# One score product per head over up to 512 key columns, in a two-layer mixer and expert kernel

**Profiler page.** One profiled execution on the slowest core, in us unless ns is written; L12 is line 12 of the kernel. 1 busy time (PEld: TensorE's weight loads), 2 busy tenths in 40 slices (PEclk: granted clock), 3 DMA queues, 4 the chain that ended last, 5 costly groups with the idle time before them and its releaser, 6 DMA issues.

```text
span 2546.9 us, 37561 instructions
## 1 busy us (share of the span) xinstructions
PE 2301.7 (90%) x14585; PEld 1765.2 (69%) x14585; DVE 1641.2 (64%) x1927; ACT 1205.8 (47%) x1348; POOL 283.7 (11%) x246
## 2 busy tenths in 40 slices
PE   3998899999769999999959988999995999999997
PEld 1777779899546666666647777898994666666664
DVE  1345545534768889888942465454355888988885
ACT  3223323312257777777732232233122677777773
POOL 1012000001121111110011020000012101111101
PEclk8999999999879999999969999999996999999998
DMA  9351110105589999999944410111154999999995
GB/s 333 133 172 63 53 59 34 59 34 182 206 301 365 374 373 373 373 379 375 366 148 166 168 67 20 59 34 59 53 198 167 337 372 373 373 374 376 378 377 184
DMA packets 271390, 566.10 MB, mean 222 GB/s; under 512 B 10568, under 2 KB 12680, under 8 KB 271216
## 3 DMA queue, kind: packets, MB, share of 16 engines
q1 hardware_dynamic: 254848, 509.64, 55.5%
q0 software_dynamic: 14512, 48.05, 6.4%
q10 hardware_dynamic: 1904, 6.62, 0.7%
HBM read 542.71 MB, written 24.18 MB: 223 GB/s over the span
## 4 chain that ended last, share of the span: by engine, by line
PE 83%; DVE 5%; DMA 4%; issue 4%; ACT 3%; DVEq 0%; POOL 0%; SPq 0%; ACTq 0%; POOLq 0%
PE ps L1069 39%; PE ps L770 26%; PE ps L918 6%; PE ps L852 3%; PE ps L894 2%; DMA ring<-in_w_down 2%; PE ps L877 1%; PE ps L710 1%; PE ps L724 1%; DMA ring<-in_w_mod 1%; PE ps L1059 1%; PE ps L988 1%; DVE w_lo L1794 1%; DMA ring<-in_w_in 1%; ACT w_hi L1378 1%
## 5 line engine op out<-in xcount | busy, mean ns | idle before, releaser
L1794 DVE TENSOR_TENSOR w_lo<-ring,w_hi 128x2048 fp32r<-128x2048 f32 x378 | 864.6, 2288 | 134.9 <-ACT w_hi L1378 134.1
L1378 ACT ACTIVATE w_hi<-ring 128x2048 fp32r<-128x2048 f32 x384 | 736.7, 1920 | 315.8 <-PE ps L1069 257.8
L1069 PE MATMUL ps<-w_hi,xT 128*80 128x512 f32 x2048 | 649.1, 396 | 2.2 <-DVE xT L1800 2.2
L770 PE MATMUL ps<-WH,HTH 128*128 128x256 f32 x1840 | 540.3, 294 | 14.7 <-ACT Y L1304 9.0
L770 PE MATMUL ps<-ringL,HTH 128*128 128x256 f32 x1840 | 520.1, 283 | 0.0
L770 PE MATMUL ps<-WH,HTL 128*128 128x256 f32 x1840 | 519.6, 282 | 0.0
L1069 PEld LDWEIGHTS ps<-w_hi,xT 128*80 128x80 f32 x2048 | 306.0, 149 | 173.1 <-issue 4.6
L1069 PE MATMUL ps<-w_lo,xT 128*80 128x512 f32 x1024 | 406.0, 397 | 0.0
L770 PEld LDWEIGHTS ps<-WH,HTH 128*128 128x128 f32 x1840 | 351.6, 191 | 42.2 <-issue 23.1
L770 PEld LDWEIGHTS ps<-ringL,HTH 128*128 128x128 f32 x1840 | 351.9, 191 | 0.8
L770 PEld LDWEIGHTS ps<-WH,HTL 128*128 128x128 f32 x1840 | 351.0, 191 | 0.0
(11 more groups left out here) (198 smaller groups left out, 2145.0 us busy)
## 6 DMA issues: line engine op xcount, KB each, us to landing
ring<-in_w_gate SPq DMA_DIRECT2D x128, 1024.0 KB, 11.3
ring<-in_w_up SPq DMA_DIRECT2D x128, 1024.0 KB, 10.2
ring<-in_w_down SPq DMA_DIRECT2D x128, 1024.0 KB, 11.8
ring<-in_w_mod SPq DMA_DIRECT2D x23, 2048.0 KB, 8.1
ring<-in_w_in SPq DMA_DIRECT2D x18, 2048.0 KB, 7.9
ring<-in_w_out SPq DMA_DIRECT2D x4, 2048.0 KB, 10.6
ring<-in_w_o SPq DMA_DIRECT2D x4, 1536.0 KB, 6.4
Y<-x_save POOLq DMA_DIRECT2D x10, 512.0 KB, 7.4
```

The source lines that it names most:

```text
L770: last = nc.tensor.matmul(dst, a[:, t, k], w, start=k == 0 and i == 0, stop=k == KB - 1 and i == 2)
L1069: last = nc.tensor.matmul(ps[0:CE, bank], lhs[:, a, kb], w[:, u, k], start=kb == 0 and i == 0, stop=kb == KB - 1 and i == 2)
L1378: nc.scalar.activation(w_hi[:, u % UB], ring[:, raw[0], 4 * (u % 2):4 * (u % 2) + 4], ACT.Copy).then_inc(hi_ready, 1)
L1794: TT(w_lo[:, u % UB], ring[:, raw[0], 4 * (u % 2):4 * (u % 2) + 4], w_hi[:, u % UB].bitcast(f32), ALU.subtract).then_inc(lo_ready, 1)
```

**Old kernel.**

| | us |
|---|---|
| median of 3 runs (lowest, highest) | 2548.26 (2548.24, 2552.01) |
| profiled execution, its own time | 2548.74 |
| span of the profiled execution | 2546.9 |
| PE busy (share of the span) | 2301.7 (90%) |
| PE weight loads | 1765.2 (69%) |
| VectorE busy | 1641.2 (64%) |
| ScalarE busy | 1205.8 (47%) |
| share of TensorE in the chain that ended last | 83% |
| share of that chain on the score products, L852 | 3% |

**Reference program.**

```python
# branch a, latent tiles: a query block of 128 sees its own block of keys, the one before, the one after, and the cache
band = jnp.abs(si - BLOCK - qi) <= WINDOW                  # WINDOW = BLOCK = 128
mask = band[None] & inside[:, None, :]
s_loc = jnp.where(mask, einsum('bnqkgd,bnskd->bnkgqs', qb, kb) * scale, -inf)
s_ctx = einsum('bnqkgd,btkd->bnkgqt', qb, ck) * scale
p = softmax_with_sink(concatenate([s_loc, s_ctx], axis=-1), sink)
# branch c, latent tiles: all four blocks and the cache, no mask
sc = einsum('bqkgd,btkd->bkgqt', qi, k) * scale
p = softmax_with_sink(sc, None)
```

**Patch.** The blocks of a pair, all but the last, become one product per head (`own` blocks of 128 columns, up to 512); the last block is one more product per head. In branch a each head's scores get a bank pair of their own (head 1 begins at column 1024 instead of 896), so that up to 512 columns lie in one bank. In branch c head 1 still begins at column 896, in the bank that holds the fifth block of head 0, and its product of 512 columns is cut into 128 and 384 at the bank's edge. The mask of branch a becomes one product per head over the 256 or 384 columns of the latent blocks, from a table [before | zeros | after].

```diff
-        maskr = sb("maskr", [128, 2, 128], f32r)
+        maskr = sb("maskr", [128, 384], f32r)
...
-        s_pair = psf[:, 0:1792].rearrange("p (k c) -> p k c", k=2)
+        s_pairs = (psf[:, 0:2048].rearrange("p (k c) -> p k c", k=2), psf[:, 0:1792].rearrange("p (k c) -> p k c", k=2))
...
-                    for i, b in enumerate(blocks):
+                    s_pair, n = s_pairs[br], len(blocks)
+                    own = max(n - 1, 1)
+
+                    def part(kv, i, size, start):
+
+                        r, b = slice(64 * kv, 64 * kv + 64), blocks[i]
+                        return nc.tensor.matmul(s_pair[:, kv, 128 * i:128 * i + 128 * size],
+                                                qoT[r, 3 * br + g, 128 * t:128 * t + 128],
+                                                kT[r, br, 128 * b:128 * b + 128 * size], start=start, stop=True,
+                                                skip_group_check=True)
+
+                    last = part(0, 0, own, True)
+                    if own == 4:
+                        part(1, 0, 1, True).then_inc(bank_shared, 1)
+                        part(1, 1, 3, True)
+                        pe.wait_ge(bank_shared, l * NS * 3 + j - NP // 2 + 1)
+                    else:
+                        last = part(1, 0, own, True)
+                    if n > 1:
                         for kv in range(2):
-                            r = slice(64 * kv, 64 * kv + 64)
-                            if i == 4 and kv == 0:
-                                pe.wait_ge(bank_shared, l * NS * 3 + j - NP // 2 + 1)
-                            last = nc.tensor.matmul(s_pair[:, kv, 128 * i:128 * i + 128],
-                                                    qoT[r, 3 * br + g, 128 * t:128 * t + 128],
-                                                    kT[r, br, 128 * b:128 * b + 128], start=i <= kv, stop=True,
-                                                    skip_group_check=True)
-                        if i == 0 and len(blocks) == 5:
-                            last.then_inc(bank_shared, 1)
-                        if br == 0 and t < NS and b in (t - 1, t + 1):
-                            for kv in range(2):
-                                nc.tensor.matmul(s_pair[:, kv, 128 * i:128 * i + 128], identr[:, :],
-                                                 maskr[:, 0 if b < t else 1], start=False, stop=True,
-                                                 skip_group_check=True)
+                            last = part(kv, n - 1, 1, False)
+                    if br == 0 and t < NS:
+                        lo = 0 if t else 128
+                        for kv in range(2):
+                            last = nc.tensor.matmul(s_pair[:, kv, 0:128 * own], identr[:, :], maskr[:, lo:lo + 128 * own],
+                                                    start=False, stop=True, skip_group_check=True)
                     last.then_inc(s_done, 1)
...
-            nc.vector.tensor_copy(maskr[:, :, :], mask[:, :, :]).then_inc(round_ready, 1)
+            nc.vector.tensor_copy(maskr[:, 0:128], mask[:, 0])
+            nc.vector.tensor_scalar(maskr[:, 128:256], ident[:, :], 0.0, None, ALU.mult)
+            nc.vector.tensor_copy(maskr[:, 256:384], mask[:, 1]).then_inc(round_ready, 1)
```

More of the change, by code:

```diff
@@ L1270, in exps @@
                     n, b, v = 128 * len(blocks), j % 2, 2 * j + kv
+                    s_pair = s_pairs[br]
                     act.wait_ge(nm_ready, l * NP + j + 1)
@@ L1606, in peak @@
                     dve.wait_ge(s_done, l * NP + j + 1)
-                    link(nc.vector.tensor_reduce(mx[:, b], s_pair[:, :, 0:n], axis=AX.X, op=ALU.max))
+                    link(nc.vector.tensor_reduce(mx[:, b], s_pairs[br][:, :, 0:n], axis=AX.X, op=ALU.max))
                     if br == 0:
```

**After the run.** The kernel needs nearly the same time, 0.3% less.

The changed kernel takes 2541.95 us in the median against 2548.26 us: ratio 0.997, 95% interval 0.9961 to 0.9978, about 6.3 us faster. The span of its profiled execution is 2540.3 us, against 2546.9 us.

The account below looks back on a forecast made before the run. The prediction took TensorE to bound both branches. It summed 2548.3 + 6.5 (branch c) - 5.9 (branch a) = 2548.9 us, predicting 2549 us, between 2542 and 2559, with 0.46 for within 0.2%.

Parts of the forecast that it names:

- TensorE bounds both branches: Both attention branches: TensorE is busy all of 30 us in branch c and 42 of 45 us in branch a.
- Branch a gives 7.9 us, a quarter of it lost in idle time: 5.9 us: Branch a, 12 pairs of each kind: 12 x 0.15 + 12 x 0.51 = 7.9 us removed, 5.9 us counted.
- one head's second record beside the next head's first: Score products of both branches: the heads overlap only in such places, and longer products leave fewer of them.
- Idle time absorbs a quarter: Branch a: some of TensorE's idle time absorbs saving, so three quarters of 7.9 us are counted, 5.9 us.
- Masks cost 0.34 us (256 columns) and 0.44 us (384): Branch a after the change: a pair's masks take 0.34 us in an edge tile, 0.44 us in an inner one.
- Branch c costs 0.27 us a pair, 6.5 us: Branch c scores: about 1.58 us a pair instead of 1.31, adding 6.5 us over 12 pairs and 2 layers.
- overlap lost altogether in 512 columns: Branch c, slower side: a pair takes 2.15 us, 20 us more, kernel 2562 us; slower by over 0.2%: 0.32.
- The heads overlap as well as before and only branch a's saving stays: Faster side: branch c's scores lose no overlap, branch a's saving remains, kernel 2542 us; faster by over 0.2%: 0.22.

**Why the forecast of no change was wrong.**

The forecast was 2549 us, no change. The main cause of the measured 6.3 us is branch a, and there the place of the masks: behind the last score product instead of between the score products. With branch a's part undone the kernel takes 2554.2 us and not 2541.95 us, so that part is worth 12.3 us; with the score products cut back to one per block and the masks left at the end, branch a keeps its length within 0.4 us, and with the masks cut back to 128 columns and left at the end, within 0.6 us. No run has both of these at once, so the place is shown with either the long score products or the wide masks beside it, not alone. Branch c works against it: its scores take 1.62 us a pair instead of 1.31 us, 3.2 us a layer.

- **TensorE bounds both branches.** Right. Both branches changed by what TensorE's products changed.
- **Branch a gives 7.9 us, a quarter of it lost in idle time: 5.9 us.** This term was mis-sized and made the forecast fail: in the profiled executions branch a is 15.8 us shorter. By the starts of the records a pair of an inner tile is 0.80 us shorter (forecast 0.51), one of an edge tile 0.34 us (forecast 0.15), and 12 x 0.80 + 12 x 0.34 = 13.7 us. Two steps of the working were off. The first was how the heads overlap. I read the trace of the kernel before as "one head's second record beside the next head's first". Its rows fit better with the two heads side by side from the start: each head's records in a row, 0.107 us per 128 columns, and about 0.2 us once for a stretch of 64-row products. That gives 6 x 0.107 + 0.2 = 0.84 us for an edge tile and 8 x 0.107 + 0.2 = 1.06 us for an inner one. Measured, from the first score to the first mask, are 0.85 us and 1.07 us; forecast were 0.95 and 1.28. The second was the way out: after 64-row products the first gate product held up the next by 0.23 us, after a 128-row mask by 0.12 us, which the forecast did not count. For an inner tile the 0.80 us are made up of 0.41 us in the scores (0.42 + 0.64 + 0.42 us in three runs before, 1.07 us in one now), 0.29 us in the masks (two times 0.37 us before, 0.45 us now) and 0.11 us in the way out.
- **Idle time absorbs a quarter.** Wrong. TensorE idled 18.2 us in branch a of layer 0 before and 18.5 us after; the whole gain went through.
- **Masks cost 0.34 us (256 columns) and 0.44 us (384).** Right: 0.34 and 0.45 us. But width has little to do with the gain: with narrow masks at the end branch a takes 149.5 and 149.9 us, with wide ones 149.7 and 149.4 us.
- **Branch c costs 0.27 us a pair, 6.5 us.** The number came out by luck (0.30 us a pair, 6.5 us for both layers, since one pair in each layer hides it), as the reason did not: the forecast had the heads lose overlap in long products. Heads side by side would have taken 10 x 0.107 + 0.2 = 1.27 us for products of 512 and 128 columns, no more than before. What costs is a wait. The kernel has the last blocks wait for head 1's product of the first block, which shares a bank with them; the change put that 128-column product behind head 0's product of 512 columns. It starts beside the long one, but reports only when the long one has ended: the weights of the last blocks were released at 402.18 us, after two records in the chain that ran from 401.06 to 402.14 us, and had waited 0.67 us. The last four records then take 0.42 us, as four do that stand alone. With the 128-column product moved ahead of the long one, and nothing else changed, the scores take 1.28 us and the kernel 2533.4 us, ratio 0.9941 to the kernel before. The page "TensorE: Matmul & The Clock Gate" of the Trainium skill says in Part 3, under "The mechanism", that products are monotone in program order in their starts and their ends. By the rule on the ends a wait on a short product behind a long one is a wait on the long one, and the trace agrees with it here: 16.2 us of waits, 24 times, gone with the order. On the starts the trace differs: of the two records that a plain f32 product leaves, the second of head 0's 512-column product starts at 401.52 us, after both of head 1's 128-column product behind it in the program (400.99 and 401.21 us).
- **The clock.** Not in the forecast. A stretch of 3.4 us at 0.50 in the middle of branch a disappeared in both layers, 1.6 us each; it is absent in all four profiled kernels with the masks at the end, and there in the two with the masks between the scores. In layer 0 a stretch early in branch a was 3.4 us longer and took 1.0 us back. Stretches at the end of branch c were new in the changed kernel and cost 1.4 and 2.6 us. They also came with the 128-column product moved ahead, where branch c has no wait, and failed to come with narrow masks and with branch a undone, where branch c is that of the changed kernel, so they are not a sure part of the change. Why the clock fell in one place and not in another is not shown.

Summed over the profiled executions: branch a 15.8 us less (13.7 of it in the products, the rest clock), branch c 6.4 us more, its end 4.0 us more. That is 5.4 us of the 6.6 us between the spans. The remaining 1.2 us lies outside the attention stages: the first scores come 2.0 us later than before (211.2 and 209.2 us), and the rest of the kernel takes 3.2 us less. No run shows whether the change has a part in either; the stretch between the layers alone varies by 3 us among profiled kernels that do not differ in it.

Of the rivals, "overlap lost altogether in 512 columns" (2562 us) did not happen. "The heads overlap as well as before and only branch a's saving stays" was right about the overlap, but the wait hid it. That its 2542 us is the time measured is luck: it took 5.9 us for branch a and nothing for branch c, where 15.8 us and 6.4 us were measured.

**What to carry to other kernels.**

Products that are 64 rows deep and 128-row products should stand in blocks of their own kind: here a run of half-height products cost 0.2 us beyond its records, and a pair of 128-column masks between two such runs 0.37 us, where two masks in a row of masks cost 0.22 us. A semaphore that a short product raises came here only when the long product ahead of it had ended, so a product that something waits for goes first. Where two heads fill the two halves of the array, as here, the time goes by the records of one head, not of both.

**What the runs showed that I had not expected.**

- Two f32 products on array rows 0 to 63 and 64 to 127 run side by side also when their lengths differ: 512 and 128 + 384 columns, and the last blocks, in 1.28 us.
- A 128-column f32r product 128 rows deep costs about 0.11 us in a row of such, nearly as much as a 256-column one (0.12 us).
- With the masks at the end the clock stayed at 1.00 where it had dropped to 0.50 for 3.4 us, in both layers of four profiled kernels, though TensorE was idle 1.58 us ahead of that place in the kernel before and in the changed one alike.
